# A retrieval walk placed by a modelled clock, and a quad's products on PE issued one row earlier

**Profiler page.** How to read it: one execution, slowest core, us unless ns; L and a number is a source line. 1 busy time by engine, 2 the same in 40 slices (tenths; PEclk the granted TensorE clock), 3 DMA queues, 4 the chain that set the end, 5 groups by cost and what they waited for, 6 DMA issues and landing times.

```text
span 2626.6 us, 30003 instructions
## 1 busy us (share of the span) xinstructions
PE 1794.8 (68%) x10772; PEld 1218.2 (46%) x10772; DVE 1459.4 (56%) x4012; ACT 716.9 (27%) x1607; POOL 730.1 (28%) x650
## 2 busy tenths in 40 slices
PE   8998898468995767798777676778656433233333
PEld 7877686346663544476555454556544100000000
DVE  1048101346556867666544357887345776577764
ACT  1245301022345654521112135654111100011000
POOL 0000000213332423342222233334222544344442
PEclk9999998789997988899888787877887655566655
DMA  4420245878998877999999999999999999999996
GB/s 168 144 96 1 95 145 190 342 302 349 420 421 340 330 260 284 373 411 421 417 372 364 383 420 411 386 393 406 377 407 422 420 421 420 366 421 421 421 421 280
DMA packets 134851, 882.75 MB, mean 336 GB/s; under 512 B 16688, under 2 KB 23216, under 8 KB 32304
## 3 DMA queue, kind: packets, MB, share of 16 engines
q0 software_dynamic: 92880, 673.75, 63.4%
q1 hardware_dynamic: 24448, 171.37, 17.0%
q10 hardware_dynamic: 17376, 35.72, 3.9%
HBM read 860.80 MB, written 19.98 MB: 335 GB/s over the span
## 4 chain that ended last, share of the span: by engine, by line
PE 42%; DMA 38%; DVE 8%; issue 5%; ACT 3%; POOL 2%; ACTq 0%; SPq 0%; DVEq 0%; POOLq 0%; another core or an unknown queue 0%
DMA uv<-in_exp_uv,idx 25%; PE psum L580 17%; PE psum L856 10%; PE psum L876 6%; PE psum L594 3%; DMA kT<-in_exp_uv,idx 3%; DMA v<-in_exp_uv,idx 2%; POOL uv L554 2%; DMA xs<-hx 2%; DVE uv L1521 2%; DMA scs<-work 1%; DMA srch<-scs 1%; DMA w<-in_wts 1%; ACT L899 1%; DMA w<-in_exp_uv,idx 1%
## 5 line engine op out<-in xcount | busy, mean ns | idle before, releaser
L554 POOL DMA_INDIRECT uv<-in_exp_uv,idx x490 | 559.7, 1142 | 1544.2 <-PE psum L856 926.7
L1521 DVE CUSTOM_DVE_ANT_0 uv<-uv,xs 128x1024 f32<-128x1024 f32 x490 | 594.2, 1223 | 419.6 <-DMA uv<-in_exp_uv,idx 381.8
L856 PE MATMUL psum<-uv,wst 128*32 128x512 f32 x1960 | 425.7, 857 | 404.1 <-DVE wst L1498 376.7
L580 PE MATMUL psum<-xn,w 128*128 128x256 f32 (+1 forms) x3072 | 596.2, 354 | 19.7 <-DMA w<-in_wts 15.9
L580 PEld LDWEIGHTS psum<-xn,w 128*128 128x128 f32 x3072 | 518.7, 197 | 119.4 <-issue 46.5
L856 PEld LDWEIGHTS psum<-uv,wst 128*32 128x32 f32 x1960 | 74.9, 137 | 583.7 <-DVE wst L1498 426.0
L1173 ACT ACTIVATE small<-small 128x4 f32<-128x4 f32 x160 | 32.8, 205 | 801.8 <-DVE small L1521 795.2
L856 PE MATMUL psum<-v,wst 128*32 128x512 f32 x296 | 145.0, 898 | 59.9 <-DVE wst L1498 59.9
L856 PE MATMUL psum<-kT,wst 128*32 128x512 f32 x148 | 116.4, 973 | 91.8 <-DVE wst L1498 91.2
L899 ACT ACT_TABLE_LOAD x122 | 156.5, 1283 | 29.6 <-issue 18.0
L1521 DVE CUSTOM_DVE_ANT_0 v<-v,xs 128x1024 f32<-128x1024 f32 x74 | 90.3, 1222 | 71.4 <-DMA v<-in_exp_uv,idx 54.8
(11 more groups left out here) (174 smaller groups left out, 2413.2 us busy)
## 6 DMA issues: line engine op xcount, KB each, us to landing
w<-in_wts SPq DMA_DIRECT2D x144, 1024.0 KB, 9.5
xs<-hx ACTq DMA_DIRECT2D x80, 128.0 KB, 11.1
w<-in_caches SPq DMA_DIRECT2D x8, 1024.0 KB, 9.9
uv<-in_exp_uv,idx POOLq DMA_INDIRECT x490, 16.6
srch<-scs ACTq DMA_DIRECT2D x40, 128.0 KB
scs<-work ACTq DMA_DIRECT2D x16, 256.0 KB, 8.9
u<-in_keys SPq DMA_DIRECT2D x3, 1024.0 KB, 9.8
hx<-y ACTq DMA_DIRECT2D x5, 512.0 KB, 8.6
```

Of the source, the lines that this page charges most:

```text
L554: nc.gpsimd.indirect_dma_start(out=uv[SLOT[m]], out_offset=None, in_=exp_uv, in_offset=bass.IndirectOffsetOnAxis(ap=idx[k % IDX_RING][:, 4 ...
L580: last = nc.tensor.matmul(bank(n)[:, part * T:(part + 1) * T], wslot[position(n) % W_RING][:, k, part * P:(part + 1) * P], rows_of[:, k, : ...
L856: last = nc.tensor.matmul(psum[32 * j:32 * j + 32, s, :], wst[k % 2][:, j, :], uv[SLOT[item_of(4 * k + j)]][:, D + s * 512:D + (s + 1) * 512],
L1521: nc.vector.tensor_tensor_reduce(row, row, xs[:, j, :], 1.0, 0.0, ALU.mult, ALU.add, a_dot[k % 2][:, j:j + 1]).then_inc(dots, 1)
```

**Timings so far.**

| | before |
|---|---|
| time, median of 3 runs | 2635.13 us |
| the profiled execution's span | 2626.6 us |
| PE, busy | 1794.8 us (68%) |
| DVE, busy | 1459.4 us (56%) |
| ACT, busy | 716.9 us (27%) |
| POOL, busy | 730.1 us (28%) |
| moved by DMA | 882.75 MB, 336 GB/s in the mean |
| share of the chain that ended last: PE, DMA, DVE, issue | 42%, 38%, 8%, 5% |

**Task.**

```python
z  = rms_norm(x, g_mix) @ w_in              # q | k | v | conv GLU in | gates
A  = diff_attend(q, k, v, lam, mask)        # 8 heads, two maps
C  = conv_branch(c, hist, w_dw, ...)        # GLU, depthwise conv of 31 taps, LayerNorm, swish
h  = x + (sigmoid(g_a) * (A @ w_attn_out) + sigmoid(g_c) * (C @ w_conv_out)) @ w_out
xn = rms_norm(h, g_ffn)
q  = (xn @ w_pq).reshape(128, 8, 2, 128)    # per tile of 128 tokens
s  = einsum('thpd,hpkd->thpk', q, sub_keys)
ts, ti = top_k(s, 16)
best_s, best_j = top_k(all 16 x 16 sums of ts[.., 0], ts[.., 1], 16)
idx = expert numbers of best_j;  g = softmax(best_s)
w   = g * gelu(einsum('thkd,td->thk', expert_u[idx], xn))
y   = h + einsum('thk,thkd->td', w, expert_v[idx])
```

**Patch.**

`Weave` no longer spends a rate of gathers. It carries a modelled clock `now` (advanced by the cost of each front step and by `GATHER_US` and an extra for each gather), a modelled DMA (`bus`: 2.5 us for each MB, weight blocks among it), the times at which slots come free and at which gathers land. A gather is placed once it has landed by this model; a search's pieces are placed once their scores have been stored and loaded by it. The first four gathers of a tile wait 11 us behind the gathers four places before. The costs of the steps are changed. On PE the products of quad k move from gather 4(k+1)+1 to 4(k+1), and on DVE the adding of the finished tile from q = 5 to q = 4.

```diff
@@ -139,50 +139,97 @@
 
     def __init__(self, gather, search):
         self.gather, self.search = gather, search
-        self.i, self.due, self.held = 0, 0.0, 0
-        self.scored, self.known, self.asked, self.route, self.piece = 0, 0, 0, 0, 1
+        self.now, self.bus, self.asks = 0.0, 0.0, 0.0
+        self.i, self.slots, self.extra = 0, FIRST_SLOTS, 0.0
+        self.asked, self.route, self.piece, self.piece_at = 0, 0, 1, 0.0
+        self.scored_at, self.asked_at, self.idx_at = [], [], []
+        self.landed, self.done_at, self.freed = [], [], []
+
+    def carry(self, megabytes):
+        self.bus = max(self.bus, self.now) + megabytes * US_PER_MB
+
+    def scored(self, routes):
+        while len(self.scored_at) < routes:
+            self.scored_at.append(self.now)
+
+    def issue(self):
+        n = len(self.landed)
+        while n < min(GATHERS, TOPK * self.route) and n - self.slots < len(self.freed):
+            self.asks = max(self.asks + ASK_US, self.idx_at[n // TOPK])
+            if n >= self.slots:
+                self.asks = max(self.asks, self.freed[n - self.slots])
+            self.bus = max(self.bus, self.asks + LANDING_US) + US_PER_MB
+            self.landed.append(self.bus)
+            n += 1
+
+    def may_ask(self):
+        n = self.asked
+        direct = n < DIRECT
+        return n < min(len(self.scored_at), self.route + 2) and self.now >= self.scored_at[n] + (0 if direct else STORE_US)
+
+    def may_search(self):
+        if self.route >= self.asked or self.i < TOPK * (self.route - 2) + 3 * self.piece - 3:
+            return False
+        if self.piece == 1:
+            return self.now >= self.asked_at[self.route] + (1 if self.route < DIRECT else LOAD_US)
+        return self.now >= self.piece_at + (2 if self.piece == PIECES - 1 else 0)
+
+    def may_gather(self):
+        if self.i >= min(GATHERS, TOPK * self.route) or self.now < self.landed[self.i]:
+            return False
+        tile, q = divmod(self.i, PER_TILE)
+        return tile == 0 or q >= 4 or self.now >= self.done_at[self.i - 4] + TOKENS_US
 
     def go_on(self):
         pieces = 0
         while True:
-            if self.asked < min(self.known, self.route + 2):
+            self.issue()
+            if self.may_ask():
                 self.search(self.asked, 0)
+                self.asked_at.append(self.now)
                 self.asked += 1
-            elif self.route < self.asked and pieces < 2 and self.i >= TOPK * (self.route - 2) + 3 * self.piece - 3:
+            elif pieces < 2 and self.may_search():
                 self.search(self.route, self.piece)
+                self.piece_at = self.now
                 self.piece += 1
                 pieces += 1
                 if self.piece == PIECES:
+                    self.idx_at.append(self.now + 1)
                     self.route, self.piece = self.route + 1, 1
-            elif self.i < min(int(self.due), TOPK * self.route):
-                if self.i == PER_TILE * (self.held + 1):
-                    self.held += 1
-                    self.due = self.i - HOLD
-                else:
-                    self.gather(self.i)
-                    self.i += 1
+            elif self.may_gather():
+                self.gather(self.i)
+                self.now += GATHER_US + self.extra
+                self.done_at.append(self.now)
+                if self.i % 4 == 0 and self.i > 0:
+                    self.freed += [self.now + 3.5] * 4
+                self.i += 1
             else:
                 return
 
     def pay(self, cost):
-        self.due += cost * GATHERS_PER_US
+        self.now += cost
         self.go_on()
-        self.known = self.scored
-        self.due = min(self.due, self.i + 4.0)
 
     def close(self):
         while self.i < GATHERS:
-            self.due = self.i + 1
+            self.now += 1.5
             self.go_on()
 
 
-
-GATHERS_PER_US = 0.40
-HOLD = 3
-COST_GLU = (7, 7, 5)
-COST_CONV = (5, 5, 4)
-COST_ATTEND = (5, 6, 6)
+US_PER_MB = 2.5
+ASK_US = 1.3
+LANDING_US = 8.0
+STORE_US = 10.0
+LOAD_US = 11.0
+TOKENS_US = 11.0
+GATHER_US = 0.95
+DIRECT = 0
+COST_GLU = (7.1, 7.1, 3.8)
+COST_OUT = (7.1, 7.1, 4.7)
+COST_ATTEND = (2.8, 4.0, 2.7)
+COST_CONV = (3.0, 3.2, 2.5)
 COST_ONORM = (1.5, 1.5, 1)
+EXTRA_US = (0.5, 0.8, 0.5)
 PIECES = 6
 ATTEND_STEPS = (19, 19, 19)
 
@@ -208,13 +255,14 @@
     pay = weave.pay
 
     def block(name, g, i, cost):
+        weave.carry(1)
         for part in range(2):
             do(name, g, i, part)
             pay(cost / 2)
 
     for g in range(GROUPS):
         do("norm", g)
-        pay(8)
+        pay(6)
         for j in range(DT):
             if j >= 1:
                 do("glu_out", g, j - 1)
@@ -237,6 +285,7 @@
             if 2 <= s < 10:
                 do("sums", g, s - 2)
         do("values_out", g, 3)
+        weave.extra = EXTRA_US[g]
         for s in range(ATTEND_STEPS[g]):
             if s < 2 * DT:
                 do("diags", g, s // 2, s % 2)
@@ -247,16 +296,19 @@
                 pay(COST_CONV[g])
             elif s == 2 * DT:
                 do("conv_end", g)
+        if g >= 1:
+            weave.slots += 2
         if mark:
             mark(("attended", g), weave.i)
+        weave.extra = 0.0
         block("gates", g, 0, COST_GLU[g])
         do("lnsum", g)
-        pay(2)
+        pay(3)
         for h in range(HEADS + 1):
             do("onorm", g, h)
             pay(COST_ONORM[g])
         do("lnsq", g)
-        pay(4)
+        pay(6)
         for j in range(DT + 1):
             if j < DT:
                 do("gates_out", g, j)
@@ -270,17 +322,17 @@
             if i >= 1:
                 do("out_out", g, i - 1)
             if i < 4:
-                block("out", g, i, COST_GLU[g])
+                block("out", g, i, COST_OUT[g])
         do("rows", g)
-        pay(6)
+        pay(7 * NT[g])
 
         def scored(h):
             do("scores_out", g, h)
-            weave.scored = PH * FIRST_TILE[g] + (h + 1 if h < PH - 1 else PH * NT[g])
+            weave.scored(PH * FIRST_TILE[g] + (h + 1 if h < PH - 1 else PH * NT[g]))
 
         first = 0
         if g == 0:
-            block("query", g, 0, 7)
+            block("query", g, 0, COST_GLU[g])
             do("query_out", g, 0)
             do("scores", g, 0)
             scored(0)
@@ -295,6 +347,8 @@
             if first <= h - 2 < PH:
                 do("scores", g, h - 2)
             pay(1)
+        if g == LIVE:
+            weave.slots += 3
         if mark:
             mark(("routed", g), weave.i)
     weave.close()
@@ -845,7 +899,7 @@
             last.then_inc(sp_ps, 1)
 
         def gather(i):
-            if i % 4 != 1 or i < 4:
+            if i % 4 != 0 or i < 4:
                 return
             k = i // 4 - 1
             pe.wait_ge(diag_ready, k + 1)
@@ -1500,7 +1554,7 @@
 
         def gather(i):
             tile, q = divmod(i, PER_TILE)
-            if (q == 5 and tile >= 1) or i == GATHERS + 1:
+            if (q == 4 and tile >= 1) or i == GATHERS + 1:
                 m = h_item(tile - 1)
                 dve.wait_ge(v_used, 32 * tile)
                 dve.wait_ge(uv_landed[SLOT[m]], landed_in_slot(m))
```

**Outcome.** New time over old: 1.0102, so slower.

The changed kernel takes 2663.51 us (2660.39 to 2667.48, 4 runs), beside 2635.45 us of the kernel before in the same runs: 28 us more, a ratio of 1.0102 with a 95% interval of 1.0085 to 1.012. The profiled execution took 2667.48 us, its span 2665.0 us. The two profiled executions are 38 us apart (2665.0 and 2626.6 us), and the medians 28 us, so what is read from the two traces adds up to some 10 us more than the medians show.

A forecast was written before the change was run, and what follows sets the result against it. The prediction took DMA as the bound from about 1040 us and expected 40 us back of 105 us (35 plus 70) missing between 520 and 1040 us: 2635 - 40 = 2595 us, range 2548 to 2645 us.

The forecast's parts named there:

- PE will wait oftener for the weights: PE already waits 178 us for DVE's weights; more waits lengthen the front, but DMA stays full while slots come free.
- counted as full and safe: Window 1040 to 1300 us: only 12 us missing against 421 GB/s, in the stretch where DMA is the bound.
- The product one gather earlier frees four slots earlier: In the lacking stretches, slots release earlier by one row or a whole front step; GpSimd's waits there were 743 us.
- Before 460 us there is nothing to gather, and no change acts there: Start of the kernel, before 460 us: no gathers to place, so no effect expected.
- Somewhat under half of the 105 us: Windows 520 to 780 us (35 us missing) and 780 to 1040 us (70 us missing): 40 us expected back.
- From about 1040 us on the DMA is the bound: Behind 1040 us: DMA share 0.98 to 1.01, slices near the end at 420 to 422 GB/s.
- the engines' ways behind 1040 us give nothing or a few us: Behind 1040 us: changes in the engines' work yield nothing or a few us.
- The stated way to the other side: Late-placed gathers keep slots full, PE's waits delay last group's queries: 3% of 1000 us behind 1040 us lost, 2665 us.

**Why the prediction was wrong.**

The forecast was 2595 us, 40 us faster; measured were 2663.5 us, 28 us slower. The main cause is the place of a quad's products (a quad is four gathers, or rows) on PE (TensorE): at the first row of the next quad instead of the second. With the plan alone, the products left at the second row, the kernel took 2621.1 us, 13 us less than before; with the earlier products alone 2653.4 us, 19 us more; with both 2663.5 us. The plan gives a third of what was forecast, and the earlier products take three times of that back. (DVE's adding of a finished tile, four times in the kernel and once at its end, moved with the products in these runs and was not measured by itself.)

**"PE will wait oftener for the weights ... That lengthens the front, but the front ends long before the last gather, and the DMA stays full as long as slots come free": the step that failed.** The wait was seen, its direction too, and it was priced at nothing. It went from 178 to 305 us between 520 and 1960 us; with the plan alone it was 201 us. In this kernel PE stands at the product of a quad with the matmuls of the front (the layer's own blocks of weights) behind it. The Trainium skill, "TensorE: Matmul & The Clock Gate", section "The mechanism" in Part 3, says that matmuls start and end strictly in program order; the trace agrees, with a wait of 5.29 us up to 1125.5 us, in the last 2.7 us of which the operand of the front's next matmuls was ready and none ran. Not all of the longer waits is new idle time: PE was idle for 386 us of that stretch, beside 350 us with the plan alone. Its products also grew longer, 0.172 instead of 0.164 us for one matmul. One quad's product behind a wait took 3.64 us at a granted clock of 0.50, one without a wait 1.92 us at 1.00. A rough estimate from these numbers is 36 us of idle time and 13 us of longer products, beside the 42 us between the two kernels.

One walk orders front steps and gathers for every engine, so a held front holds the next gathers too. The last matmuls of the front's search scores, in the third group, started at 2078.7 us, beside 2045.5 us before and 2024.5 us with the plan alone. In the window 1040 to 1300 us, counted as full and safe, the rate fell from 402 to 370 GB/s, 20 us of the loss. With the products put back it is 404 GB/s.

**"The product one gather earlier frees four slots earlier": not so in time.** An instruction that stands earlier in the order ran no earlier here, since what it needs was not there. GpSimd's wait for PE, over all slots between 520 and 1960 us, was 882 us before and 892 us with the earlier products alone, and 865 us both in the changed kernel and with the plan alone. What got shorter is DVE's wait for landings in the main buffer, `uv` (225 to 168 us with the products alone): the delay had stood there before, and had moved to PE. When DVE made the weights ahead of that first row's dot product, so that PE waited neither for that row's landing nor for its 1.2 us, the changed kernel took 2642.4 us: that is 21 of the 42 us that the move costs under the plan. What the other half goes to was not tried.

**The other direction is no better.** With the plan and the products one row later than before, PE's waits for weights fell to 109 us and the time was 2668.6 us. GpSimd waited 886 instead of 865 us for slots, and the stretch from 780 to 1040 us moved 303 instead of 347 GB/s. That late slots cost the time is argued from these numbers and not shown by itself: in that run the plan's own model of when slots come free was further from the kernel than in any other, and how much of the 47 us is due to this was not tried.

**"Before 460 us there is nothing to gather, and no change acts there": a cost was missed.** The plan works the first gather at 508 instead of 473 us. From 260 to 520 us the rate fell from 195 to 171 GB/s, 15 us at 421 GB/s. The plan waits for the first gather to land by its clock, but has no term for the load of the first tile's token rows. DVE stood 31.7 us for these, and PE stood 43.9 us at the first quad's product. The same stand, 43.1 us, is there with the plan alone, so it is a price of the plan and no part of the 42 us. It lay inside the 13 us gained; what the plan would give without it was not tried. A run with the searches placed earlier had its first gather at 486 us and took 2673.6 us, but it moved every later search too.

**Somewhat under half of the 105 us that the two lacking windows (520 to 1040 us) miss was to come back: too large, and of one window only.** 780 to 1040 us gained 18 us in the changed kernel (307 to 336 GB/s), with the plan alone 25 us (347 GB/s). The window 520 to 780 us gained nothing with the plan alone (364 GB/s as before), and lost 12 us in the changed kernel (344 GB/s). With the plan alone the kernel is 39 us ahead at gather 224, 24 us ahead at gather 256, where GpSimd had stood 41 us for route indices, and 6 us behind at gather 304. Why the plan gives its lead back there stays open: the attempt to hold gathers back ahead of that point, in the kernel with both parts, took 2680.4 us.

**"From about 1040 us on the DMA is the bound", and "the engines' ways behind 1040 us give nothing or a few us": the first right of the kernel before and of the end of all, the second wrong.** The last 240 gathers take 641 to 653 us in each of six kernels, at 420 to 422 GB/s in most slices. The Trainium skill, "HBM Reference", section "Specifications (TRN2)", puts a core that streams alone at about 425 GB/s; the trace agrees. But "bound" held only as long as nothing upstream was held: a DMA share of 0.98 was no reserve, and behind 1040 us the engines' waits cost 20 us up to 1300 us and 11 us up to 1560 us.

**The stated way to the other side** was that PE's new waits delay the last group's queries, with 2665 us. That is nearly the time measured, and half of the mechanism: the last group's scores came 33 us later. The forecast gave "slower" a chance of 0.17 and left this price out of its sum. The other half, that the plan's clock places gathers late and slots stay full, is spoken against by the plan alone, which is faster. The 2665 us were worked out as 3% of 1000 us and not from the waits, so that they come so near is luck.

**What to carry to other kernels.**

Where one fixed order serves all engines, moving a product next to its producer need not make it earlier: here it moved the wait to the engine that does the product. If that engine also carries the main stream, its wait is the dear one, and its work behind the wait can run at the lower clock (3.64 instead of 1.92 us for one product here). Look first at what the producer does between its inputs and its output (here 1.2 us of another row's work stood ahead of the weights) and shorten that. Keep some distance: with the products at the first, second and third row of the next quad the kernel took 2663.5, 2621.1 and 2668.6 us. A plan that places work by when its data land must hold every load that the work waits for (here the token rows of the first tile). And test the parts of a change apart: here a gain of 0.5% lay under a loss of 1.5%.
